# Who rounds and splits the weight sums of a seven-product down projection: moving pieces between VectorE, GpSimd and ScalarE

## The chip, the cores and the metric

The kernel runs on one core of a Trainium2 chip. The metric is the device time of one execution in microseconds (us); the kernel before was timed three times, at 1731.69, 1734.19 and 1735.16 us (median 1734.19). The engines are called by the names of the profile: PE is TensorE (matmuls), PEld its weight loads, DVE is VectorE, ACT is ScalarE, POOL is GpSimd, SP issues most transfers.

## The reference, cut to what matters

A two-layer encoder step over 576 tokens (512 of a prompt, 64 of a running stream) of width 1024. Layer 0 mixes tokens by a state-space scan, layer 1 by a chunked gating MLP. After each mixer stand a LayerNorm, a squared-ReLU MLP and another LayerNorm. The change touches the MLP and the LayerNorm in front of it alone:

```
def layer_norm(x, g, b):
    mu = mean(x); var = mean((x - mu)**2)
    return (x - mu) * rsqrt(var + 1e-5) * g + b

def sq_relu_ffn(x, w1, w2):           # w1 1024 x 4096, w2 4096 x 1024
    return square(relu(x @ w1)) @ w2

x = layer_norm(ALPHA * x + mixer(x), ln1_g, ln1_b)
x = layer_norm(ALPHA * x + sq_relu_ffn(x, w1, w2), ln2_g, ln2_b)
```

All of it is fp32.

## The kernel before

**Products in three parts.** PE takes operands that are rounded to a shorter form of fp32 (fp32r). To keep accuracy, every operand is split into a rounded part and a low part (the value minus its rounded part), and every product is three matmuls: high by high, high by low, low by high. So each weight has to be rounded (`wh`) and subtracted (`wl`) before PE may use it. Activations are held transposed, 128 features by 576 tokens, in two halves of 288.

**Weight units.** Weights stream from HBM in units of 128 x 1024, into a ring of four places (`wraw`, over which `wl` is written, and `wh`). SP loads unit u once unit u - 4 is through. Within the MLP, POOL rounds and subtracts each unit (`split`, lines 624 to 627), outside it ACT and DVE do it. PE works a unit of an up projection off as 48 matmuls (line 762).

**The MLP of one layer.** The hidden width of 4096 is cut into four chunks c = 0 to 3 of four steps i; an up step has two units (j = 0, 1). `FFN_STEPS` gives the order: the steps of chunk 0, the first step of chunk 1, the down block of chunk 0, the other steps of chunk 1, the first of chunk 2, the down block of chunk 1, and so on. PE runs on the un-normalised x; the LayerNorm is applied behind the product. For each up unit ACT copies two columns (`cd`, 1519), DVE forms mean*c - product (`ta`, 2219), which frees the unit's PSUM banks (`slot_evac`), then multiplies it by `rstd` (2222), and ACT takes ReLU (1521), the square (1524) and the rounded square (1530). DVE and ACT then make the low parts and, in chunks 0 to 2, sums of hidden tiles (2233 to 2245, 1535). In chunk 0 DVE and ACT normalise the eight residual tiles besides (2227, 2230, 1541).

**A down block.** The down blocks of chunks 0 to 2 use seven products for a two by two block of weights and hidden tiles where plain multiplication has eight. A block has four *pairs* p of units a and b. DVE makes the weight sums of a pair (`weight_sums`: s1 = a21 + a22, s2 = s1 - a11, a21 := a11 - a21 in place, s4 = a12 - s2; lines 2274 to 2282). ACT rounds unit a, the three sums and the two halves of b (`weight_sums_hi`, 1550 to 1558); POOL makes the seven low parts of 128 x 512 (`split_sums`, 644). PE then runs 84 matmuls (line 816) in four groups of 24, 24, 24 and 12 (`sum_products`, below G1 to G4), and each group has its own waits: for banks that DVE must have emptied (`slot_evac`, `st_acc`) and for low parts (`ws_lo`, `w_ready`). DVE adds the products into the result r as they come (`down_pair`: *second* 2294 behind G1, *upper* 2299 and *dsum* 2305 behind G2, *lower* 2318 behind G3, *last* 2320 behind G4) and prepares the next pair's sums between these. In the block of chunk 2 it also folds the accumulated first product in (2309 to 2314). The first pair of a block is prepared during the up step before the block, and there its bank pairs are those of that step's two units. Chunk 3 is done with eight plain products.

Each engine runs its own instruction list strictly in order; semaphores alone order the engines against each other.

Of the kernel before, what the change touches and what calls it, by code (L numbers as in the profile page):

```python
# [617 lines left out]
def pool_program(pool, m, A):  # L618
# [20 lines left out]
    def split_sums(q, u):  # L639

        a, b = u % RING, (u + 1) % RING

# [4 lines left out]
        pool.wait_ge(S.ws_sum, 4 * q + 3)
        low(m.wl[:, a, 0:HALF], m.wraw[:, a, 0:HALF], m.wh[:, a, 0:HALF]).then_inc(S.ws_lo, 1)
        n = weight_sum(q, 0)
        pool.wait_ge(S.ws_hi, 4 * q + 1)  # L650
        low(m.sum_l[n][:, :], m.sum_s[n][:, :], m.sum_h[n][:, :]).then_inc(S.ws_lo, 1)
        pool.wait_ge(S.ws_hi, 4 * q + 2)
        low(m.wl[:, b, 0:HALF], m.wraw[:, b, 0:HALF], m.wh[:, b, 0:HALF]).then_inc(S.ws_lo, 1)
        n = weight_sum(q, 1)
        pool.wait_ge(S.ws_sum, 4 * q + 4)
        pool.wait_ge(S.ws_hi, 4 * q + 3)
        low(m.sum_l[n][:, :], m.sum_s[n][:, :], m.sum_h[n][:, :]).then_inc(S.ws_lo, 1)
        low(m.wl[:, a, HALF:UNIT], m.wraw[:, a, HALF:UNIT], m.wh[:, a, HALF:UNIT]).then_inc(S.w_ready, 1)
        n = weight_sum(q, 2)
        pool.wait_ge(S.ws_hi, 4 * q + 4)  # L660
        low(m.sum_l[n][:, :], m.sum_s[n][:, :], m.sum_h[n][:, :]).then_inc(S.ws_lo, 1)
        pool.wait_ge(S.w_hi, u + 2)
        low(m.wl[:, b, HALF:UNIT], m.wraw[:, b, HALF:UNIT], m.wh[:, b, HALF:UNIT]).then_inc(S.w_ready, 1)
# [1977 lines left out]
```

## Time and profile before

| | |
|---|---|
| median of three runs | 1734.19 us |
| the profiled execution | 1734.18 us, its span 1732.5 us |
| PE busy | 1652.2 us (95%) |
| DVE busy | 1214.6 us (70%) |
| POOL busy | 784.4 us (45%) |
| ACT busy | 636.7 us (37%) |
| share of the chain that ended last | PE 72%, DVE 15%, ACT 6% |
| granted PE clock, mean | 0.985 of full speed |

Times inside the trace count from the start of the span. The first layer's MLP stands at about 511 to 955 us, with its down blocks from 591.85, 695.98 and 799.75 us; the second layer's stands 768 us later (blocks from 1359.96, 1464.06 and 1567.90 us). A busy PE is not a PE at its peak: what shows is the idle time before an instruction and who ended it, which stands in square brackets in a timeline and behind the second bar in a list of groups. A "PEclk" of 1.00 is the 2.4 GHz level, 0.50 the 1.2 GHz level.

### The profile page before, as it was taken

To read this page: it belongs to the slowest core of one execution; us is meant where nothing else is said; L and a number is where in the kernel's file an instruction comes from. 1 tells how busy PE (TensorE), PEld (TensorE's weight loads), DVE (VectorE), ACT (ScalarE), POOL (GpSimd) and SP (SyncE) were. 2 spreads that over 40 slices of the span, in tenths; PEclk is the share of its full clock that TensorE was granted. 3 is DMA by queue.
4 is the path that set the end of the run, shared out by engine and by line. 5 is a ranking of instruction groups with operands and counts; after the bars stand their busy time and mean duration, and the time that the engine had idled before them with its cause. 6 is when DMAs were issued, how large, how long until landed. Compare 5 with 4: busy or idle time off the path is not lost.

```text
span 1732.5 us, 30250 instructions
## 1 busy us (share of the span) xinstructions
PE 1652.2 (95%) x11954; PEld 1606.5 (93%) x11954; DVE 1214.6 (70%) x2016; ACT 636.7 (37%) x1051; POOL 784.4 (45%) x601
## 2 busy tenths in 40 slices
PE   9999999999998899898899999999998899997996
PEld 9999999999998899898899788999998899997996
DVE  7789999998658767757548724964368857667546
ACT  4465555555223524424132502210134514233125
POOL 0000000000666383874756355555554584856753
PEclk9999999999999999999999999999999999998998
DMA  5223333332222122222223322222221222322222
GB/s 196 92 74 109 98 99 109 98 95 68 91 74 74 62 91 80 83 88 62 75 75 95 122 85 86 92 79 74 76 83 62 66 93 74 94 79 72 74 86 68
DMA packets 44482, 149.54 MB, mean 86 GB/s; under 512 B 5057, under 2 KB 10817, under 8 KB 43073
## 3 DMA queue, kind: packets, MB, share of 16 engines
q1 hardware_dynamic: 37888, 129.98, 23.5%
q10 hardware_dynamic: 6464, 17.74, 3.3%
q8 instruction: 93, 1.52, 0.4%
q14 instruction: 37, 0.30, 0.1%
HBM read 142.55 MB, written 5.15 MB: 85 GB/s over the span
## 4 chain that ended last, share of the span: by engine, by line
PE 72%; DVE 15%; ACT 6%; issue 3%; POOL 2%; DMA 2%; ACTq 0%; DVEq 0%; SPq 0%; POOLq 0%
PE ps L762 43%; PE ps L816 10%; PE ps L1095 5%; DVE ta L2222 2%; DVE ta L2219 2%; ACT ta L1521 2%; PE ps L748 2%; PE ps L749 2%; PE ps L750 2%; DVE hid_l L2233 2%; DMA wraw<-wstream 2%; PE ps L800 1%; ACT hq L1524 1%; DVE hid_s L2243 1%; PE ps L996 1%
## 5 line engine op out<-in xcount | busy, mean ns | idle before, releaser
L762 PE MATMUL ps<-xh,wh 128*128 128x288 f32 x1888 | 411.7, 299 | 13.9 <-DVE ta L2219 12.7
L762 PE MATMUL ps<-xl,wh 128*128 128x288 f32 x1888 | 408.8, 298 | 0.0
L762 PE MATMUL ps<-xh,wl 128*128 128x288 f32 x1888 | 408.0, 298 | 0.0
L624 POOL TENSOR_TENSOR tick<-tick 128x1 f32<-128x1 f32 x136 | 43.1, 317 | 697.2 <-DVE wl L1687 428.4
L627 POOL TENSOR_TENSOR wl<-wraw,wh 128x1024 fp32r<-128x1024 f32 x136 | 341.7, 2512 | 11.3
L762 PEld LDWEIGHTS ps<-xh,wh 128*128 128x128 f32 x1888 | 306.5, 191 | 16.4 <-issue 16.3
L762 PEld LDWEIGHTS ps<-xh,wl 128*128 128x128 f32 x1888 | 307.9, 190 | 0.0
L762 PEld LDWEIGHTS ps<-xl,wh 128*128 128x128 f32 x1888 | 306.7, 190 | 0.0
L644 POOL TENSOR_TENSOR wl<-wraw,wh 128x512 fp32r<-128x512 f32 x96 | 133.1, 1386 | 177.3 <-ACT wh L1550 129.2
L762 PE MATMUL ps<-h,wh 128*128 128x288 f32 x1088 | 190.5, 297 | 0.0
L816 PE MATMUL ps<-hid_h,wh 128*128 128x288 f32 x384 | 119.1, 310 | 48.2 <-POOL sum_l L644 26.0
L762 PEld LDWEIGHTS ps<-h,wh 128*128 128x128 f32 x1088 | 159.7, 189 | 0.7 <-issue 0.4
L625 POOL TENSOR_SCALAR wh<-wraw 128x1024 fp32r<-128x1024 f32 x136 | 151.4, 1113 | 0.0
L2219 DVE SCALAR_TENSOR_TENSOR ta<-mean,cd,ps 128x576 f32<-128x576 f32 x64 | 51.9, 811 | 113.1 <-ACT cd L1519 113.1
L816 PEld LDWEIGHTS ps<-hid_h,wh 128*128 128x128 f32 x384 | 75.1, 196 | 54.7 <-issue 26.6
L762 PE MATMUL ps<-h,wl 128*128 128x288 f32 x544 | 116.5, 296 | 0.0
L816 PE MATMUL ps<-hid_l,wh 128*128 128x288 f32 x384 | 116.0, 302 | 0.0
L816 PE MATMUL ps<-hid_h,wl 128*128 128x288 f32 x384 | 115.9, 302 | 0.0
L644 POOL TENSOR_TENSOR sum_l<-sum_s,sum_h 128x512 fp32r<-128x512 f32 x72 | 114.6, 1591 | 0.0
L1521 ACT ACTIVATE ta<-ta,cd 128x576 f32<-128x576 f32 x64 | 49.8, 778 | 153.4 <-DVE ta L2222 153.4
L816 PE MATMUL ps<-hid_h,sum_h 128*128 128x288 f32 x288 | 87.7, 305 | 0.0
L762 PEld LDWEIGHTS ps<-h,wl 128*128 128x128 f32 x544 | 87.5, 189 | 0.0
(314 smaller groups left out, 3395.5 us busy)
## 6 DMA issues: line engine op xcount, KB each, us to landing
wraw<-wstream SPq DMA_DIRECT2D x240, 512.0 KB, 3.5
acb<-acum_scratch ACTq DMA_DIRECT2D x8, 1152.0 KB, 6.1
out_y<-r SPq DMA_DIRECT2D x8, 288.0 KB, 2.2
xr<-x ACTq DMA_DIRECT2D x4, 288.0 KB, 6.4
xr<-x SPq DMA_DIRECT2D x4, 288.0 KB, 6.3
hs<-ssm_in ACTq DMA_DIRECT2D x8, 128.0 KB, 6.1
out_ssm_s<-hsn ACTq DMA_DIRECT2D x8, 128.0 KB, 6.5
out_ssm_p<-hp ACTq DMA_DIRECT2D x8, 128.0 KB, 1.9
```

Source lines behind the costliest of these rows:

```text
L624: pool.tensor_tensor(m.tick[:, 1:2], m.tick[:, 0:1], m.tick[:, 0:1], ALU.add)
L625: pool.tensor_scalar(m.wh[:, s], m.wraw[:, s], 1.0, 1.0, ALU.mult, ALU.mult).then_inc(S.w_hi, 1)
L627: pool.tensor_tensor(m.wl[:, s], m.wraw[:, s], m.wh[:, s], ALU.subtract).then_inc(S.w_ready, 1)
L644: return pool.tensor_tensor(out, of, rounded, ALU.subtract)
L748: mm(out, w_hi, x[0], start=start, stop=False)
L749: mm(out, w_hi, x[1], start=False, stop=False)
L750: return mm(out, w_lo, x[0], start=False, stop=stop)
L762: last = mm(m.ps[:, 2 * s + h, 0:moving.shape[-1]], part, moving, start=(k, n) == (0, 0), stop=(k, n) == (KT - 1, 2))
L816: return mm(bank, w, hidden_place(m, c, i, part == 1)[:, x], start=start and (i, part) == (0, 0), stop=stop and (i, part) == (3, 2))
L1095: return mm(m.ps[0:n, V_BANK[t], :], x[:, k, t * P:t * P + n], w[:, s, kk * 512:kk * 512 + 512], start=(k, part) == (0, 0), stop=(k, part) ...
L1521: f(m.ta[:, j], m.ta[:, j], ACT.Relu, bias=m.cd[:, j, 1:2], scale=-1.0).then_inc(S.rl_ready, 1)
L2219: stt(halves(ta), m.mean[:, :, :], m.cd[:, j, 0:1], bank_pair(m, u % 2), ALU.mult, ALU.subtract).then_inc(m.slot_evac[u % 2], 1)
```

## The change

Four things, all in the MLP of both layers:

1. In the down blocks POOL makes only three of a pair's seven low parts (both halves of a, the second half of b; `direct_lows`). DVE makes the other four (`sum_low`: of the three sums and of the first half of b), and PE waits for them by `ws_lo`, for POOL's first by the new `wd_lo`.
2. In the up steps POOL no longer rounds; ACT does (`weight_hi`, one 128 x 1024 copy), two units ahead, in front of `hidden_unit`. POOL's low part of a unit is made in two halves (`lows`).
3. For the LayerNorm in front of each MLP, ACT writes rstd into PSUM (banks 4 to 6, columns from 288), and DVE writes mean*rstd into PSUM beside it. The multiplications and subtractions that use them read one operand from PSUM. The pairs' accumulators go to banks 7, 6, 5, 4, with a wait on PE in pair 1.
4. Order: at a step before a block, DVE makes the first pair's sums and low parts, and ACT their roundings, before the step's first unit is normalised; before, they stood behind it. ACT rounds both of a pair's plain pieces first.

```diff
+    def direct_lows(q, u):
         a, b = u % RING, (u + 1) % RING
+        pool.wait_ge(S.w_hi, u + 2)
+        pool.wait_ge(S.ws_sum, 4 * q + 3)
+        low(m.wl[:, a, 0:HALF], m.wraw[:, a, 0:HALF], m.wh[:, a, 0:HALF]).then_inc(S.wd_lo, 1)
+        pool.wait_ge(S.ws_sum, 4 * q + 4)
+        low(m.wl[:, a, HALF:UNIT], m.wraw[:, a, HALF:UNIT], m.wh[:, a, HALF:UNIT]).then_inc(S.w_ready, 1)
+        low(m.wl[:, b, HALF:UNIT], m.wraw[:, b, HALF:UNIT], m.wh[:, b, HALF:UNIT]).then_inc(S.w_ready, 1)
+    def lows(u):
+        s = u % RING
         pool.wait_ge(S.w_hi, u + 1)
+        low(m.wl[:, s, 0:HALF], m.wraw[:, s, 0:HALF], m.wh[:, s, 0:HALF])
+        low(m.wl[:, s, HALF:UNIT], m.wraw[:, s, HALF:UNIT], m.wh[:, s, HALF:UNIT]).then_inc(S.w_ready, 1)
...
+        if p == 1:
+            pe.wait_ge(S.t_ready, 2 * hidden_pair(layer, c + 1, 0) + 2)
         pe.wait_ge(m.slot_evac[s0], slot_turn(u))
-        pe.wait_ge(S.ws_lo, 5 * q + 2)
+        pe.wait_ge(S.wd_lo, q + 1)
+        pe.wait_ge(S.ws_lo, 4 * q + 1)
...
+            f(rstd_in_psum(m), thirds(m.msq[:, :, :].rearrange("p h t -> p (h t)")), ACT.Exp, scale=-0.5
+              ).then_inc(S.d_dev, 1)
...
             if kind == "up":
-                hidden_unit(layer, c, i, 0, u0)
-                if i == 0 and c > 0:
-                    weight_sums_hi(pair_of(layer, c - 1, 0), u0 + DOWN_AT[c - 1])
-                hidden_unit(layer, c, i, 1, u0)
+                for j in range(2):
+                    at = UP_AT[c, i] + j
+                    if at + 2 in ups:
+                        weight_hi(u0 + at + 2)
+                    elif i == 0 and c > 0 and j == 0:
+                        weight_sums_hi(pair_of(layer, c - 1, 0), u0 + DOWN_AT[c - 1])
+                    hidden_unit(layer, c, i, j, u0)
...
-        tt(halves(ta), halves(ta), m.rstd[:, :, :], ALU.mult).then_inc(S.t_ready, 1)
+        tt(thirds(ta), thirds(ta), rstd_in_psum(m), ALU.mult).then_inc(S.t_ready, 1)
...
+    def sum_low(q, u, j):
+        dve.wait_ge(S.ws_hi, 4 * q + (1, 3, 4, 2)[j])
+        if j == 3:
+            b = (u + 1) % RING
+            out, of, rounded = m.wl[:, b, 0:HALF], m.wraw[:, b, 0:HALF], m.wh[:, b, 0:HALF]
+        else:
+            n = weight_sum(q, j)
+            out, of, rounded = m.sum_l[n][:, :], m.sum_s[n][:, :], m.sum_h[n][:, :]
+        tt(out, of, rounded, ALU.subtract).then_inc(S.ws_lo, 1)
...
             weight_sums(q + 1, u + 2, 0)
+            sum_low(q + 1, u + 2, 0)
...
+        if p < 3:
+            sum_low(q + 1, u + 2, 3)
+            sum_low(q + 1, u + 2, 1)
         dve.wait_ge(S.gemm_done, u + 1)
...
         tt(lower, bank_pair(m, s0), lower, ALU.add).then_inc(m.slot_evac[s0], 1)
+        if p < 3:
+            sum_low(q + 1, u + 2, 2)
...
+                if i == 0 and c > 0:
+                    q, u = pair_of(layer, c - 1, 0), u0 + DOWN_AT[c - 1]
+                    for which in range(2):
+                        weight_sums(q, u, which)
+                    for j in (0, 3, 1, 2):
+                        sum_low(q, u, j)
                 normalized(layer, c, i, 0, u0)
-                if i == 0 and c > 0:
-                    for which in range(2):
-                        weight_sums(pair_of(layer, c - 1, 0), u0 + DOWN_AT[c - 1], which)
```

First place, DVE in the up step before the block of chunk 1. Before: `sum_s` are the weight sums, `ta` the normalisation of the step's two units.

```order
L2233 TENSOR_TENSOR hid_l_119<-hid_s_124,hid_h_114 128x1152 [waits hid_sum_hi]
L2219 SCALAR_TENSOR_TENSOR ta<-mean,cd,ps 128x576 [waits hid_hi,cd_ready]
L2222 TENSOR_TENSOR ta<-ta,rstd 128x576 [waits slot_evac1]
L2274 TENSOR_TENSOR sum_s_137<-wraw 128x512 [waits gemm_done,w_in0,w_in3]
L2277 TENSOR_TENSOR sum_s_138<-sum_s_137,wraw 128x512 [waits ws_sum,st_done]
L2278 TENSOR_TENSOR wraw<-wraw 128x512
L2282 TENSOR_TENSOR sum_s_139<-wraw,sum_s_138 128x512 [waits ws_sum,st_done]
L2219 SCALAR_TENSOR_TENSOR ta<-mean,cd,ps 128x576 [waits hid_hi,cd_ready]
```

After, at the same place (lines have other numbers, `sum_l` and `wl` are the low parts):

```order
L2260 TENSOR_TENSOR hid_l_119<-hid_s_124,hid_h_114 128x1152 [waits hid_sum_hi]
L2301 TENSOR_TENSOR sum_s_137<-wraw 128x512 [waits gemm_done,w_in0,w_in3]
L2304 TENSOR_TENSOR sum_s_138<-sum_s_137,wraw 128x512 [waits ws_sum,st_done]
L2305 TENSOR_TENSOR wraw<-wraw 128x512
L2309 TENSOR_TENSOR sum_s_139<-wraw,sum_s_138 128x512 [waits ws_sum,st_done]
L2320 TENSOR_TENSOR sum_l_133<-sum_s_137,sum_h_129 128x512 [waits ws_hi]
L2320 TENSOR_TENSOR wl<-wraw,wh 128x512 [waits ws_hi]
L2320 TENSOR_TENSOR sum_l_134<-sum_s_138,sum_h_130 128x512 [waits ws_hi]
L2320 TENSOR_TENSOR sum_l_135<-sum_s_139,sum_h_131 128x512 [waits ws_hi]
L2246 SCALAR_TENSOR_TENSOR ta<-mean,cd,ps 128x576 [waits hid_hi,cd_ready]
```

Eight instructions now stand ahead of the one that frees the first unit's banks, where none of them stood before.

Second place, DVE in one pair of the block of chunk 1, before:

```order
L2294 TENSOR_TENSOR r<-ps,r 128x2x288 [waits st_done,slot_evac0,rn_ready]
L2274 TENSOR_TENSOR sum_s_140<-wraw 128x512 [waits gemm_done,w_in2,w_in1]
L2277 TENSOR_TENSOR sum_s_137<-sum_s_140,wraw 128x512 [waits ws_sum,st_done]
L2278 TENSOR_TENSOR wraw<-wraw 128x512
L2299 TENSOR_TENSOR r<-ps,r 128x576 [waits st_acc,st_done]
L2282 TENSOR_TENSOR sum_s_138<-wraw,sum_s_137 128x512 [waits ws_sum,st_done]
L2305 TENSOR_TENSOR dsum<-ps,dsum 128x288
L2318 TENSOR_TENSOR r<-ps,r 128x576 [waits gemm_done]
L2320 TENSOR_TENSOR r<-ps,r 128x288 [waits gemm_done]
```

And after (2332 is *second*, 2338 *upper*, 2360 *lower*, 2364 *last*):

```order
L2332 TENSOR_TENSOR r<-ps,r 128x2x288 [waits st_done,slot_evac0,rn_ready]
L2301 TENSOR_TENSOR sum_s_140<-wraw 128x512 [waits gemm_done,w_in2,w_in1]
L2304 TENSOR_TENSOR sum_s_137<-sum_s_140,wraw 128x512 [waits ws_sum,st_done]
L2305 TENSOR_TENSOR wraw<-wraw 128x512
L2320 TENSOR_TENSOR sum_l_136<-sum_s_140,sum_h_132 128x512 [waits ws_hi]
L2338 TENSOR_TENSOR r<-ps,r 128x576 [waits st_acc,st_done]
L2309 TENSOR_TENSOR sum_s_138<-wraw,sum_s_137 128x512 [waits ws_sum,st_done]
L2344 TENSOR_TENSOR dsum<-ps,dsum 128x288
L2320 TENSOR_TENSOR wl<-wraw,wh 128x512 [waits ws_hi]
L2320 TENSOR_TENSOR sum_l_133<-sum_s_137,sum_h_129 128x512 [waits ws_hi]
L2360 TENSOR_TENSOR r<-ps,r 128x576 [waits gemm_done]
L2320 TENSOR_TENSOR sum_l_134<-sum_s_138,sum_h_130 128x512 [waits ws_hi]
```

Three of DVE's four new low parts stand ahead of *lower*, which frees the banks of the next pair's G1; the fourth stands behind it.

## Rows read from the trace of the kernel before

**Rows 1.** Groups by line: name, form, count | busy us, mean ns | idle before.

```profile
L816 PE MATMUL ps<-hid_h,wh 128*128 128x288 f32 x384 | 119.1, 310 | 48.2 <-POOL sum_l L644 26.0 <-DVE r L2318 15.2 <-DVE r L2294 6.8
...
L2222 DVE TENSOR_TENSOR ta<-ta,rstd 128x576 f32<-128x576 f32 x64 | 69.0, 1078 | 2.2
...
L1550 ACT ACTIVATE wh<-wraw 128x1024 fp32r<-128x1024 f32 x24 | 25.2, 1048 | 22.6 <-DMA wraw<-wstream 22.6
...
L2227 DVE TENSOR_TENSOR r<-r,rstd 128x576 f32<-128x576 f32 x16 | 25.1, 1567 | 0.0
...
L1558 ACT ACTIVATE wh<-wraw 128x512 fp32r<-128x512 f32 x24 | 14.8, 615 | 0.0
```

**Rows 2.** Timeline of PE, chunk 0: start, duration us, engine, operation, idle before.

```profile
540.04 0.37 PE L762 MATMUL ps<-xh,wh 128*128 128x288 f32 x1 [0.88 <-DVE ta L2219]
...
558.73 0.58 PE L762 MATMUL ps<-xh,wh 128*128 128x288 f32 x1 [5.62 <-DVE ta L2219]
...
591.85 0.58 PE L816 MATMUL ps<-hid_h,wh 128*128 128x288 f32 x1 [4.60 <-POOL sum_l L644]
...
629.64 0.37 PE L816 MATMUL ps<-hid_h,wh 128*128 128x288 f32 x1
```

**Rows 3.** Timeline of PE, block of chunk 1: starts of pairs 0, 1, 3.

```profile
695.98 0.37 PE L816 MATMUL ps<-hid_h,wh 128*128 128x288 f32 x1 [3.57 <-POOL sum_l L644]
...
707.51 0.37 PE L816 MATMUL ps<-hid_h,wh 128*128 128x288 f32 x1 [0.18 <-POOL sum_l L644]
...
733.31 0.37 PE L816 MATMUL ps<-hid_h,wh 128*128 128x288 f32 x1 [0.15 <-POOL sum_l L644]
```

**Rows 4.** Timeline of PE, block of chunk 2: pairs 0, 1, 3, next unit.

```profile
799.75 0.37 PE L816 MATMUL ps<-hid_h,wh 128*128 128x288 f32 x1 [3.68 <-POOL sum_l L644]
...
815.66 0.40 PE L816 MATMUL ps<-hid_h,wh 128*128 128x288 f32 x1 [3.02 <-DVE r L2318]
...
846.02 0.41 PE L816 MATMUL ps<-hid_h,wh 128*128 128x288 f32 x1 [2.28 <-DVE r L2318]
...
858.01 0.37 PE L762 MATMUL ps<-xh,wh 128*128 128x288 f32 x1 [0.60 <-DVE r L2318]
```

**Rows 5.** Busy time in stretches: window, its us, PE, PEld, DVE, ACT, POOL, PEclk.

```profile
800.00:803.40 3.40, 3.40 (x16) 3.40 (x16) 1.43 (x2) 1.87 (x3) 3.40 (x3) 0.51 0.00 0
...
846.00:849.40 3.40, 3.38 (x25) 3.38 (x26) 0.33 (x1) 0.00 (x0) 3.40 (x5) 1.00 0.32 117
```

**Rows 6.** Timeline of DVE and POOL, pair 0 of chunk 1.

```profile
700.20 1.71 DVE L2274 TENSOR_TENSOR sum_s<-wraw 128x512 f32<-128x512 f32 x1
702.01 1.61 DVE L2277 TENSOR_TENSOR sum_s<-sum_s,wraw 128x512 f32<-128x512 f32 x1
...
701.31 1.76 POOL L644 TENSOR_TENSOR wl<-wraw,wh 128x512 fp32r<-128x512 f32 x1
```

**Rows 7.** Timeline of DVE and POOL, pair 1 of chunk 1.

```profile
715.31 0.75 DVE L2294 TENSOR_TENSOR r<-ps,r 128x576 f32<-128x576 f32 x1
715.98 0.68 DVE L2274 TENSOR_TENSOR sum_s<-wraw 128x512 f32<-128x512 f32 x1
...
718.64 1.41 DVE L2282 TENSOR_TENSOR sum_s<-wraw,sum_s 128x512 f32<-128x512 f32 x1
...
718.20 1.30 POOL L644 TENSOR_TENSOR wl<-wraw,wh 128x512 fp32r<-128x512 f32 x1 [3.43 <-DVE wraw L2278]
```

**Rows 8.** Timeline of ACT and DVE, the two units of an up step, chunk 1.

```profile
676.47 0.15 ACT L1519 ACTIVATE cd<-ps 128x2 f32<-128x2 f32 x1
...
681.24 0.15 ACT L1519 ACTIVATE cd<-ps 128x2 f32<-128x2 f32 x1
...
684.47 0.67 ACT L1530 ACTIVATE hid_h<-ta 128x576 fp32r<-128x576 f32 x1
...
687.45 0.15 ACT L1519 ACTIVATE cd<-ps 128x2 f32<-128x2 f32 x1
...
681.43 0.81 DVE L2219 SCALAR_TENSOR_TENSOR ta<-mean,cd,ps 128x576 f32<-128x576 f32 x1 [1.96 <-ACT cd L1519]
```

More of the change, by code:

```diff
@@ L210, in __init__ @@
         self.ws_lo = sem("ws_lo")
+        self.wd_lo = sem("wd_lo")
         self.st_done = sem("st_done")
@@ L552, in pair_banks, with thirds, rstd_in_psum, scaled_mean_in_psum @@
     s0, s1 = u % 2, (u + 1) % 2
-    return tuple(m.ps[:, n, 0:HT] for n in (2 * s0, 2 * s0 + 1, 2 * s1, 2 * s1 + 1, 4 + p))
+    return tuple(m.ps[:, n, 0:HT] for n in (2 * s0, 2 * s0 + 1, 2 * s1, 2 * s1 + 1, 7 - p))
+def thirds(ap):
+    return ap.rearrange("p (a b) -> p a b", a=3)
+def rstd_in_psum(m):
+    return m.ps[:, 4:7, HT:HT + T // 3]
+def scaled_mean_in_psum(m):
+    return m.ps[:, 4:7, 0:T // 3]
 def spread(ap, n):
@@ L637, in run, with low @@
                 split(4 * i + u, u % RING, 16 * i + 16 * (u // RING + 1))
-    def split_sums(q, u):
+    def low(out, of, rounded):
+        return pool.tensor_tensor(out, of, rounded, ALU.subtract)
+    def direct_lows(q, u):
         a, b = u % RING, (u + 1) % RING
-        def low(out, of, rounded):
-            return pool.tensor_tensor(out, of, rounded, ALU.subtract)
-        pool.wait_ge(S.w_hi, u + 1)
[L647 to L663, printed above, removed]
+        pool.wait_ge(S.w_hi, u + 2)
[6 more added lines that the diff above has]
+        s = u % RING
+        pool.wait_ge(S.w_hi, u + 1)
+        low(m.wl[:, s, 0:HALF], m.wraw[:, s, 0:HALF], m.wh[:, s, 0:HALF])
+        low(m.wl[:, s, HALF:UNIT], m.wraw[:, s, HALF:UNIT], m.wh[:, s, HALF:UNIT]).then_inc(S.w_ready, 1)
     def ffn(layer, u0):
@@ L669, in ffn @@
                 for j in range(2):
-                    split_one(u0 + UP_AT[c, i] + j)
+                    lows(u0 + UP_AT[c, i] + j)
             elif c < 3:
                 for p in range(4):
-                    split_sums(pair_of(layer, c, p), u0 + DOWN_AT[c] + 2 * p)
+                    direct_lows(pair_of(layer, c, p), u0 + DOWN_AT[c] + 2 * p)
             else:
@@ L1433, in layer_norm_deferred @@
         act.wait_ge(S.d_dev, 2 * n + 1)
-        f(m.rstd[:, :, :], m.msq[:, :, :], ACT.Exp, scale=-0.5).then_inc(S.d_dev, 1)
+        if n == 1:
+            f(m.rstd[:, :, :], m.msq[:, :, :], ACT.Exp, scale=-0.5).then_inc(S.d_dev, 1)
+        else:
+            f(rstd_in_psum(m), thirds(m.msq[:, :, :].rearrange("p h t -> p (h t)")), ACT.Exp, scale=-0.5
+              ).then_inc(S.d_dev, 1)
     def early_bias(k):
@@ L1550, in weight_sums_hi @@
         f(m.wh[:, a], m.wraw[:, a], ACT.Copy).then_inc(S.w_hi, 1)
+        act.wait_ge(m.w_in[b], 16 * ((u + 1) // RING + 1))
+        f(m.wh[:, b, HALF:UNIT], m.wraw[:, b, HALF:UNIT], ACT.Copy).then_inc(S.w_hi, 1)
         act.wait_ge(S.ws_sum, 4 * q + 1)
@@ L1557, in weight_sums_hi @@
         f(m.sum_h[n4][:, :], m.sum_s[n4][:, :], ACT.Copy).then_inc(S.ws_hi, 1)
-        f(m.wh[:, b, HALF:UNIT], m.wraw[:, b, HALF:UNIT], ACT.Copy).then_inc(S.w_hi, 1)
     def ffn(layer, u0):
+        ups = {UP_AT[at] + j for at in UP_AT for j in range(2)} - {0, 1, 2, 3}
         for kind, c, i in FFN_STEPS:
             if kind == "up":
-                hidden_unit(layer, c, i, 0, u0)
-                if i == 0 and c > 0:
-                    weight_sums_hi(pair_of(layer, c - 1, 0), u0 + DOWN_AT[c - 1])
-                hidden_unit(layer, c, i, 1, u0)
+                for j in range(2):
[5 more added lines that the diff above has]
+                    hidden_unit(layer, c, i, j, u0)
                 if c < 3 and not (i == 0 and c > 0):
@@ L1576, in ffn @@
                         hidden_sums_hi(layer, c + 1, 0)
+                for j in range(2):
+                    weight_hi(u0 + DOWN_AT[c] + 8 + j)
     act.wait_ge(S.tail_out, 16)
@@ L2107, in layer_norm @@
         dve.wait_ge(S.d_dev, 2 * n + 2)
-        tt(m.mr[:, :, :], m.mean[:, :, :], m.rstd[:, :, :], ALU.mult).then_inc(S.d_mr, 1)
+        if n == 1:
+            tt(m.mr[:, :, :], m.mean[:, :, :], m.rstd[:, :, :], ALU.mult).then_inc(S.d_mr, 1)
+        else:
+            tt(scaled_mean_in_psum(m), thirds(m.mean[:, :, :].rearrange("p h t -> p (h t)")), rstd_in_psum(m), ALU.mult
+               ).then_inc(S.d_mr, 1)
     def early_gate_first(k):
```

11 lines of the change are left out of this document (6 added, 5 removed).

## The prediction

> **What bounds the kernel now.** I read the page first (PE 95% busy, and 72% of the chain that ended last), then the groups by line, to see where PE stands idle, then PE's timeline at the starts of pairs, then DVE and POOL side by side within pairs. In the MLPs PE waits in two places. At the down blocks the first matmul of a group waits 48.2 us in all, for POOL's low parts and for DVE's additions [rows 1]. In the up steps of chunk 0 it waits 0.88 and 5.62 us for the normalisation [rows 2]. A pair's 84 matmuls take 11.1 to 11.4 us when nothing is late (25 start in 3.40 us at the full clock [rows 5]; the last pair of chunk 2 takes 858.01 - 846.02 - 0.60 = 11.4 [rows 4]). The other distances are longer: in chunk 1, 11.5 for pair 0 and 25.8 for pairs 1 and 2 together [rows 3]; in chunk 2, 15.9 and 30.4 [rows 4]; in chunk 0, 37.8 for the three [rows 2].
>
> What is late in a pair is an argument between DVE and POOL. A DVE sum of two SBUF operands takes 0.68 us alone, and 1.41 us when POOL is at work on one of its pieces, which takes 1.30 [rows 7]. Where both have work queued they take turns: DVE's sum lasts 1.71, POOL's next piece 1.76, DVE's next sum 1.61, each having waited for the other [rows 6]. DVE's additions from PSUM are not held up (0.75 [rows 7]).
>
> In one sentence by itself: the Trainium skill (SBUF — State Buffer, section on SBUF's two separate sides) says that DVE with two SBUF inputs and GpSimd share a port pair under an exclusive lock, and that whichever starts first keeps it for its whole instruction. These rows agree with that; the page leaves open who goes first when both wait, and on that a rival below hangs.
>
> **The change, part by part, for one MLP.** The second layer's repeats the first, so the sum is doubled.
>
> *Pairs 1 and 2 of a block.* Let a pair start at 0. G1 is through at 3.2 us, and *second* starts at about 3.5. DVE instructions then follow each other every 0.6 to 0.7 us ([rows 7], 715.31 to 715.98). In the new order: s1 at 4.2, s2 5.0, a21 5.6, the first low part 6.2, *upper* 6.8, s4 7.5, *dsum* 8.1, two low parts at 8.5 and 9.1, *lower* at 9.7, done at 10.5. Without POOL this would just fit into 11.1. But POOL's three pieces fall exactly there. Its first starts 0.15 us behind a21 ([rows 7], 718.20), waits for DVE's first low part, and then holds up s4 by 0.65. Its second waits for s4, starts while DVE does *dsum*, and holds up the next low part by 1.1. Its third follows at once, takes its turn, and holds up the last one by 1.25. *Lower* ends at 13.2 to 13.5 and the next pair starts at 13.4. That makes 26.9 for pairs 1 and 2 of chunks 0 and 1, against 25.8 in chunk 1: +1.1. Two bounds: 22.4 if no piece collides, 29 if *last* and the hidden sums behind it don't fit into DVE's wait for the next G1 (from 14.1 to 16.9 by this count). In chunk 2 three or four folds more stand before the low parts; by the same count a pair takes 14.7, and 15.9 where the clock has fallen, against 15.2: between -1.1 and +1.4 for the two, I take +0.6.
>
> *Pair 0.* The first bank pair of G1 becomes free only with the first unit's normalisation, and ACT works off the step's second unit before it rounds pair 1's sums. From the normalisation that starts the pair: its multiplication (0.76 alone), then 1.96 us until the second unit's normalisation [rows 8], its multiplication, ReLU, squares: ACT leaves that unit 3.9 us behind its cd (684.47 + 0.67 - 681.24 [rows 8]), at 6.3. Then 1.05 for a, 0.6 for b's half, 0.6 for s1 [rows 1]: only at 8.5 could the first low part start, 2.3 us later than in a later pair; a POOL piece that starts at 8.1 takes it to 9.3. *Lower* ends at 15.8, the next pair starts at 16.0. Before: 11.5 in chunk 1, so +4.5. In chunk 2 the folds make it 17.2 against 15.9: +1.3. In chunk 0 one residual tile on ACT comes on top (0.8, between the 0.615 and 1.048 of the copies [rows 1]): 16.8, and with pairs 1 and 2 43.7 against 37.8: +5.9. Bounds: 13.2 without any collision, 17.5 with the slow clock on the path.
>
> *Pair 3* prepares nothing and stays; the clock may add up to 1.5 in chunk 2 (below). I take +0.5.
>
> *Start of a block.* Before, from the point where ACT is through with the hidden sums (687.45) to the first matmul (695.98) are 8.5 us [rows 3, 8]. After: what is left of DVE's hidden low part 1.5, four sums 2.7, four low parts at 0.6, three POOL pieces in turn with them 3.8, the normalisation 0.81, 0.15 to PE: 11.3. So +2.6 to +2.8 at each of three blocks, +7.9. If nothing collided it would be 7.5 (-1.0 each).
>
> *Up steps.* The multiplications by rstd leave the shared port. In chunk 0, 8 residual multiplications come down from 1.57 to 0.75: 6.5 us; 10 of the gates' from 1.08 to 0.76: 3.2 [rows 1]. ACT gains a rounding of 1.05 per unit; of a step's two, one runs beside DVE's last hidden low part, the other lengthens the chain: 3 x 1.05 = 3.1 in chunk 0. So the chain comes out 6.6 us earlier. In chunks 1 and 2 an up step's chain is 687.45 - 676.47 = 11.0 us without POOL [rows 8], with a rounding 12.0, below the 12.7 of two units' 96 matmuls: PE bounds it, and the lag that POOL causes before, 1.4 us, goes: -2.8. Together -9.4 (bounds -13, if POOL's halved pieces hold up nothing else, and -3, if ACT's late roundings make POOL's `lows` the wait in place of the gate).
>
> *At nothing:* the wait on PE in pair 1 (by the count above its event lies some 11 us back), ACT's writing to PSUM, SP's list (unchanged; loads hang on `gemm_done` as before). Were DVE slower from three PSUM banks than from two, each 0.1 us on the 40 such instructions of a layer that lie on the chain would cost 4 us per layer; that form is in no row.
>
> **The sum.** Per layer: -9.4 (up steps) + 7.9 (starts) + 5.9 (chunk 0) + 4.5 + 1.1 (chunk 1) + 1.3 + 0.6 + 0.5 (chunk 2) = +12.4. One us of that I take off because the clock's losses in chunk 0's steps (558.73 [rows 2]) get fewer: +11.4, doubled +23. The profiled execution took 1734.18, its median is the same: **1757 us**, slower. With the bounds the same case runs from 1738 to 1777.
>
> **The rivals.**
>
> *The engine that streams keeps the port (faster).* If DVE's low parts, once begun, ran through ahead of a waiting POOL piece, the last two collisions would fall out of the sum: 2.5 us at each of three starts, 1.25 in each of nine pairs, 18.8 per layer, 37 in all: 1757 - 37 = 1720. It decides from one piece saved per pair on. By the page's rule alone, first come, it is possible; [rows 6] speak against it, with three turns in a row.
>
> *No collision at all (faster).* If POOL's pieces all fell into DVE's waits: 3.8 at each start, 2.9 in each pair 0, 2.3 in each other, 34 per layer: 1689. A sum at 1.41 in [rows 7] is against it.
>
> *The clock falls in the stalled pairs too (slower still).* In 800.0 to 803.4, behind an idle time of 3.68, the clock stood at 0.51 and 16 matmuls started in place of 25; in 846.0 to 849.4, behind 2.28, it stood at 1.00 [rows 4, 5]. The new pairs leave gaps of 2.3 to 3.6. If each cost 1.2 to 1.5 us more, 6 pairs per layer would give +16: 1773.
>
> *The terms cancel (no change).* The up steps' gain is nearer to its bound and the starts' loss is half: 1734.
>
> **Chances.** The forecast 0.56, clock 0.10, streaming 0.18, no collision 0.08, cancelling 0.08. Range 1713 to 1776: it leaves out the no-collision end and little above. A measurement of this kernel can tell about 0.2% (3.5 us) from no change. Slower takes the first two, 0.66; same 0.06; faster 0.28, with part of the cancelling case on either side.
>
> **What would show it.** In the profile after: starts of pairs 13.4 us apart in chunks 0 and 1, with the next pair's first matmul released by *lower*; pair 0 at 16; DVE low parts of which two in a pair last 1.2 to 1.9 instead of 0.68; the idle time ahead of a block 4.7 us or more and ended by the first unit's `ta`; no stall of 5.6 us in chunk 0's steps; the multiplication by rstd at 0.76 throughout. The forecast is wrong if pairs stand 12 us apart or less, or if a block's first matmul waits under 3 us.

## The result, and the profile after

The changed kernel takes **1744.72 us** (median of four runs, 1743.97 to 1746.70) against 1733.29 for the kernel before beside it (four runs): ratio 1.0067, 95% interval 1.005 to 1.0085. It is slower by 11.4 us. The prediction said slower by 23 (1757, range 1713 to 1776): the side and the range held, the mechanism for the most part, and the size was twice too large. The profiled execution has a span of 1742.2 us (1732.5 before) and a mean granted clock of 0.981 (0.985).

The groups by line first, which answer to [rows 1]. The line numbers have moved: 825 are the down products, 2249 and 2257 the multiplications by rstd, 2320 DVE's new low parts.

```profile
L825 PE MATMUL ps<-hid_h,wh 128*128 128x288 f32 x384 | 121.2, 316 | 68.4 <-issue 32.1 <-DVE r L2360 22.7 <-DVE ta L2246 13.6
...
L2320 DVE TENSOR_TENSOR sum_l<-sum_s,sum_h 128x512 fp32r<-128x512 f32 x72 | 75.1, 1050 | 0.9 <-ACT sum_h L1570 0.9
...
L2249 DVE TENSOR_TENSOR ta<-ta,ps 128x576 f32<-128x576 f32 x64 | 48.2, 754 | 2.2
...
L2320 DVE TENSOR_TENSOR wl<-wraw,wh 128x512 fp32r<-128x512 f32 x24 | 34.2, 1423 | 0.0
...
L2257 DVE TENSOR_TENSOR r<-r,ps 128x576 f32<-128x576 f32 x16 | 12.1, 754 | 1.7
```

The wait ahead of the blocks' first products rose from 48.2 to 68.4 us, and the releasers that are named are now DVE's *lower* (2360) and the first unit's `ta` (2246), where POOL's low parts stood before. "issue" are waits that the profile gives no releaser for; by their times they too end behind `ta` or *lower* (below). The multiplications take 754 ns in place of 1078 and 1567. The new low parts last 1.05 and 1.42 us on average, against 0.68 alone.

Next PE's timeline of the first layer, as in [rows 2 to 4]: start, duration, operation, idle time before. The rows are the only long wait in chunk 0's steps, then starts of pairs in the three blocks.

```profile
565.74 0.40 PE L771 MATMUL ps<-xh,wh 128*128 128x288 f32 x1 [0.84 <-POOL wl L655]
...
585.63 0.58 PE L825 MATMUL ps<-hid_h,wh 128*128 128x288 f32 x1 [6.79 <-DVE ta L2246]
601.92 0.37 PE L825 MATMUL ps<-hid_h,wh 128*128 128x288 f32 x1 [2.85 <-issue]
...
627.82 0.40 PE L825 MATMUL ps<-hid_h,wh 128*128 128x288 f32 x1 [1.51 <-DVE r L2360]
694.62 0.58 PE L825 MATMUL ps<-hid_h,wh 128*128 128x288 f32 x1 [4.00 <-issue]
709.75 0.37 PE L825 MATMUL ps<-hid_h,wh 128*128 128x288 f32 x1 [1.64 <-issue]
722.69 0.40 PE L825 MATMUL ps<-hid_h,wh 128*128 128x288 f32 x1 [1.56 <-DVE r L2360]
735.66 0.40 PE L825 MATMUL ps<-hid_h,wh 128*128 128x288 f32 x1 [1.55 <-DVE r L2360]
802.43 0.58 PE L825 MATMUL ps<-hid_h,wh 128*128 128x288 f32 x1 [3.99 <-issue]
...
850.06 0.61 PE L825 MATMUL ps<-hid_h,wh 128*128 128x288 f32 x1 [2.58 <-DVE r L2360]
```

The stall of 5.62 us in chunk 0's steps is gone, and the first block starts 6.2 us earlier than before. From there the time is given back: pairs 1 and 2 of chunks 0 and 1 take 12.9 to 13.0 us each (12.97 from 722.69 to 735.66), pair 0 takes 15.1 us in chunk 1 and 16.3 in chunk 0, and each start waits 4.0 to 6.8.

Now DVE and POOL in pair 1 of chunk 1, which answers to [rows 7]. A row of several like instructions in a run has its count behind the x.

```profile
717.24 1.12 DVE L2309 TENSOR_TENSOR sum_s<-wraw,sum_s 128x512 f32<-128x512 f32 x1
718.28 0.45 DVE L2344 TENSOR_TENSOR dsum<-ps,dsum 128x288 f32<-128x288 f32 x1
718.65 1.62 DVE L2320 TENSOR_TENSOR wl<-wraw,wh 128x512 fp32r<-128x512 f32 x1
720.20 1.77 DVE L2320 TENSOR_TENSOR sum_l<-sum_s,sum_h 128x512 fp32r<-128x512 f32 x1
721.89 0.74 DVE L2360 TENSOR_TENSOR r<-ps,r 128x576 f32<-128x576 f32 x1
...
716.20 1.61 POOL L655 TENSOR_TENSOR wl<-wraw,wh 128x512 fp32r<-128x512 f32 x1 [7.76 <-DVE wraw L2305]
718.44 2.98 POOL L655 TENSOR_TENSOR wl<-wraw,wh 128x512 fp32r<-128x512 f32 x2 [0.63 <-DVE sum_s L2309]
```

These are the three collisions that the prediction named: s4 (2309), the low part behind *dsum* and the one behind it, each against one of POOL's pieces, with *lower* (2360) last. PE starts the next pair 0.8 us after *lower* begins (722.69).

And the start of that block, DVE and then POOL:

```profile
688.05 1.79 DVE L2320 TENSOR_TENSOR sum_l<-sum_s,sum_h 128x512 fp32r<-128x512 f32 x1
689.76 1.76 DVE L2320 TENSOR_TENSOR wl<-wraw,wh 128x512 fp32r<-128x512 f32 x1
691.45 2.35 DVE L2320 TENSOR_TENSOR sum_l<-sum_s,sum_h 128x512 fp32r<-128x512 f32 x2
693.71 0.80 DVE L2246 SCALAR_TENSOR_TENSOR ta<-mean,cd,ps 128x576 f32<-128x576 f32 x1
...
687.67 4.97 POOL L655 TENSOR_TENSOR wl<-wraw,wh 128x512 fp32r<-128x512 f32 x3 [8.04 <-DVE wraw L2305]
```

Three low parts take turns with three pieces, at 1.7 us a turn; the fourth is free, and only then comes the normalisation that PE waits for (it ends at 694.51, PE starts at 694.62).

### The profile page after: what moved, and what is told of

It reads as the page before. It is cut to its first block, busy times and chain, and to the rows that moved or that the text cites. A ratio compares the mean times of both kernels' runs of the same rounds, so it can differ in the third digit from the quotient of the medians.

```text
span 1742.2 us, 30294 instructions
## 1 busy us (share of the span) xinstructions
PE 1654.9 (95%) x11954; PEld 1611.0 (92%) x11954; DVE 1205.3 (69%) x2112; ACT 693.6 (40%) x1107; POOL 577.6 (33%) x449
## 4 chain that ended last, share of the span: by engine, by line
PE 79%; DVE 13%; issue 4%; ACT 3%; DMA 0%; ACTq 0%; DVEq 0%
PE ps L771 51%; PE ps L825 9%; PE ps L1107 5%; DVE sum_l L2320 2%; PE ps L757 2%; PE ps L758 2%; PE ps L759 2%; PE ps L809 1%; DVE wl L2320 1%; PE ps L1008 1%; PE ps L991 1%; DVE sum_s L2309 1%; DVE ta L2246 1%; PE ps L1179 1%; ACT ta L1537 1%
## 5 line engine op out<-in xcount | busy, mean ns | idle before, releaser
L655 POOL TENSOR_TENSOR wl<-wraw,wh 128x512 fp32r<-128x512 f32 x184 | 254.7, 1404 | 485.4 <-ACT wh L1221 253.4
L639 POOL TENSOR_TENSOR tick<-tick 128x1 f32<-128x1 f32 x80 | 24.2, 303 | 610.3 <-DVE wl L1710 428.3
L642 POOL TENSOR_TENSOR wl<-wraw,wh 128x1024 fp32r<-128x1024 f32 x80 | 200.8, 2510 | 6.7
L825 PE MATMUL ps<-hid_h,wh 128*128 128x288 f32 x384 | 121.2, 316 | 68.4 <-issue 32.1
L1221 ACT ACTIVATE wh<-wraw 128x1024 fp32r<-128x1024 f32 x111 | 117.1, 1055 | 115.4 <-DMA wraw<-wstream 115.1
L825 PEld LDWEIGHTS ps<-hid_h,wh 128*128 128x128 f32 x384 | 77.3, 201 | 73.8 <-issue 48.2
L825 PE MATMUL ps<-hid_l,sum_h 128*128 128x288 f32 x288 | 89.6, 311 | 0.0
L825 PE MATMUL ps<-hid_h,sum_l 128*128 128x288 f32 x288 | 89.3, 310 | 0.0
```

The costliest lines, as they stand in the source:

```text
L642: pool.tensor_tensor(m.wl[:, s], m.wraw[:, s], m.wh[:, s], ALU.subtract).then_inc(S.w_ready, 1)
L825: return mm(bank, w, hidden_place(m, c, i, part == 1)[:, x], start=start and (i, part) == (0, 0), stop=stop and (i, part) == (3, 2))
L1221: f(m.wh[:, u % RING], m.wraw[:, u % RING], ACT.Copy).then_inc(S.w_hi, 1)
```

## The experiments

Each run was timed beside the kernel before on the same chip (medians 1733.3 to 1735.3). Theory: what is lost sits in DVE's in-order list, where the instructions that PE waits for stand behind low parts that POOL's pieces hold up.

**1. *Lower* first.**

```diff
-        if p < 3:
-            sum_low(q + 1, u + 2, 3)
-            sum_low(q + 1, u + 2, 1)
         dve.wait_ge(S.gemm_done, u + 1)
...
         tt(lower, bank_pair(m, s0), lower, ALU.add)...
         if p < 3:
+            sum_low(q + 1, u + 2, 3)
+            sum_low(q + 1, u + 2, 1)
             sum_low(q + 1, u + 2, 2)
```

> The changed kernel, with *lower* put in front of the two low parts (3 and 1) that VectorE does ahead of it in each pair; nothing else moves. Theory (the loss sits in VectorE's list: *lower* and the normalisation stand behind low parts that GpSimd's pieces hold up): pairs 1 and 2, now 12.95 us apart, come down to about 11.4, those of chunk 2 from 15.4 to about 14, pair 0 stays at about 15 because its low parts start late; total about 1717 (1710 to 1727). Rival (ScalarE's late rounding of the sums is what holds a pair, and not VectorE's list): the pairs stay at 12.9 and the total at 1745.

Measured: **1709.46 us**, ratio 0.9858 (0.9843 to 0.9873). Pairs 1 and 2 of chunk 1 stand 11.7 and 11.6 apart, those of chunk 2 13.0. Pair 0 of chunk 1 took 12.7 where 15 was expected, since its late low parts no longer stood ahead of its own *lower*; with chunk 2's pairs at 13.0 for the 14 expected, this is the gain beyond the forecast. DVE in chunk 1, then in chunk 2:

```profile
712.77 0.74 DVE L2357 TENSOR_TENSOR r<-ps,r 128x576 f32<-128x576 f32 x1
713.43 0.97 DVE L2320 TENSOR_TENSOR wl<-wraw,wh 128x512 fp32r<-128x512 f32 x1
714.32 1.78 DVE L2320 TENSOR_TENSOR sum_l<-sum_s,sum_h 128x512 fp32r<-128x512 f32 x1
...
817.73 1.84 DVE L2353 TENSOR_TENSOR r<-r,dsum 128x576 f32<-128x576 f32 x1
819.67 0.76 DVE L2357 TENSOR_TENSOR r<-ps,r 128x576 f32<-128x576 f32 x1
```

The low parts are still held up (0.97, 1.78), but behind *lower* (2357), where PE does not wait for them. So ScalarE's rounding is not what PE waits for in these pairs. In chunk 2 the third piece holds up a fold of two SBUF operands (2353, 1.84) ahead of *lower*, as it does in the changed kernel.

**2. The order at the start.**

```diff
-                    for j in (0, 3, 1, 2):
-                        sum_low(q, u, j)
+                    sum_low(q, u, 0)
                 normalized(layer, c, i, 0, u0)
+                if i == 0 and c > 0:
+                    sum_low(q, u, 3)
+                    sum_low(q, u, 1)
...
                 normalized(layer, c, i, 1, u0)
+                if i == 0 and c > 0:
+                    sum_low(q, u, 2)
```

> The changed kernel; in the step ahead of a down block, VectorE does the two units' normalisations between the low parts (sums, low part 0, first unit, low parts 3 and 1, second unit, low part 2) and not behind all four. Theory: the block's first matmul waits about 2 us less at each of three starts per layer (7.1, 4.3 and 4.3 become about 5, 2.3 and 2.3), so 12 us less in all, 1733 (1726 to 1740). Rival (the start waits for ScalarE's squares and roundings and not for the multiplication that VectorE does late): the stalls stay above 4 us and the total at 1745.

Measured: **1729.42 us**, ratio 0.9976 (0.9967 to 0.9985), as expected in total but not in its parts. PE, starts of pairs 0 and 1 of chunk 1; DVE's first low part in pair 0; and busy times behind the start of pair 1 (window, its us, then PE, PEld, DVE, ACT, POOL with their counts, clock, and what DMA moved):

```profile
689.61 0.37 PE L825 MATMUL ps<-hid_h,wh 128*128 128x288 f32 x1
...
704.96 0.50 PE L825 MATMUL ps<-hid_h,wh 128*128 128x288 f32 x1 [3.01 <-issue]
...
697.98 1.37 DVE L2320 TENSOR_TENSOR sum_l<-sum_s,sum_h 128x512 fp32r<-128x512 f32 x1 [0.86 <-ACT sum_h L1570]
...
704.96:708.36 3.40, 3.40 (x14) 3.40 (x15) 3.33 (x7) 0.84 (x1) 0.00 (x0) 0.51 0.15 60
```

The wait of 4.00 us at the start is gone altogether (2 were expected). Pair 0 takes as long as in the changed kernel (15.35 for 15.13): DVE's first low part for the next pair comes 8.4 us after the start in both (697.98 here, where it waits for ACT's rounding, and 702.99 there). So PE, which had no idle time ahead of pair 0 and ran it at the upper clock level, waits longer ahead of pair 1 (3.01 against 1.64). Behind that wait the clock stands at the 1.2 GHz level, and pair 1 takes 14.46 us in place of 12.94. Of the 4 us won at this start, 1.7 are lost again.

**3. rstd and scaled mean in PSUM alone**, on the kernel before.

```diff
-        tt(halves(ta), halves(ta), m.rstd[:, :, :], ALU.mult).then_inc(S.t_ready, 1)
+        tt(thirds(ta), thirds(ta), rstd_in_psum(m), ALU.mult).then_inc(S.t_ready, 1)
```

> The kernel before, with rstd and the scaled mean in PSUM alone (part three of the change); seven-product pairs, low parts and ScalarE's order as before. Theory: the multiplications by rstd fall to 0.75 us, the stall of 5.6 us in chunk 0's steps is mostly gone, the down blocks stay as they were; total about 1720 (1715 to 1727). Rival (the gain in the up steps comes from ScalarE's early rounding and GpSimd's smaller share, and a PSUM operand gains nothing): 1733.

Measured: **1715.41 us**, ratio 0.9900 (0.9884 to 0.9915). The group of the multiplication, and what is left of the stall in chunk 0's steps:

```profile
L2247 DVE TENSOR_TENSOR ta<-ta,ps 128x576 f32<-128x576 f32 x64 | 48.2, 754 | 2.2
```

```profile
555.02 0.38 PE L777 MATMUL ps<-xh,wh 128*128 128x288 f32 x1 [2.97 <-DVE ta L2244]
```

The rival falls: this part alone is worth 18 us.

**4. POOL's pieces made small.**

```diff
-        low(m.wl[:, a, 0:HALF], m.wraw[:, a, 0:HALF], m.wh[:, a, 0:HALF]).then_inc(S.wd_lo, 1)
+        low(m.wl[:, a, 0:32], m.wraw[:, a, 0:32], m.wh[:, a, 0:32]).then_inc(S.wd_lo, 1)
...
-        terms((bank_p, wh_a, wl_a, 0, 0, c == 0, c == 2),
+        terms((bank_p, wh_a, wh_a, 0, 0, c == 0, c == 2),
...
```

> The changed kernel, with GpSimd's three pieces in each down pair cut to 32 of 512 columns (same waits and signals), and TensorE reading the rounded weights where it read the low parts that GpSimd no longer makes: this leaves most of these low parts out of the result, and the number of matmuls is unchanged. Theory (it is the collision with these pieces that makes VectorE's list late): pairs 11.2 to 11.8 us apart, starts of blocks at 1.5 to 2.5 us; total about 1685 (1680 to 1700). Rival (the order of the list or ScalarE alone makes it late, with or without collisions): pairs at 12.5 or more, total 1735 or more.

Measured: **1684.58 us**, ratio 0.9714 (0.9699 to 0.9729), with DVE's order untouched; the kernel leaves out most of the low parts that POOL makes. DVE's low parts:

```profile
L2320 DVE TENSOR_TENSOR sum_l<-sum_s,sum_h 128x512 fp32r<-128x512 f32 x72 | 50.2, 703 | 5.8 <-ACT sum_h L1570 5.8
...
L2320 DVE TENSOR_TENSOR wl<-wraw,wh 128x512 fp32r<-128x512 f32 x24 | 16.7, 697 | 0.0
```

They are back at 0.70 us, and the pairs of chunk 1 at 11.2. The prediction's rival without collisions had come to 1689. The starts of chunks 1 and 2 fell to 0.9 us; that of chunk 0 kept 3.7.

**5. Both orders** (the edits of 1 and 2).

> The changed kernel with both orders of the two runs before: *lower* ahead of the low parts 3 and 1, and the normalisations between the low parts in the step ahead of a block. Theory: the two lists are late in different places, so the gains add up for the most part: the starts give 4 us each at six blocks (24 us) and pair 0 gives a few back, since the second unit's normalisation then runs inside it: 1690 (1683 to 1700). Rival (in pair 0 the one order eats the other's gain, as it did where the starts alone were mended: 4 us less at the start, 1.4 us more at the next pair): 1700 to 1709.

Measured: **1690.87 us**, ratio 0.9754 (0.9740 to 0.9767). The gains add up: 35 and 15 apart, 54 together. The 3 us between 50 and 54 are not clear of the intervals.

**6. Parts two and three without parts one and four.** The edit is the diff's `weight_hi`, `lows` and PSUM operands, on the kernel before:

```diff
-                    split_one(u0 + UP_AT[c, i] + j)
+                    lows(u0 + UP_AT[c, i] + j)
...
+                    if at + 2 in ups:
+                        weight_hi(u0 + at + 2)
```

> The kernel before with parts two and three of the change (ScalarE rounds ahead in the up steps and GpSimd does the low parts in halves there; rstd and scaled mean in PSUM), down blocks as before. Theory: the 3.3 us that TensorE still waits in the steps of chunk 0 with part three alone goes, twice: 1709 (1703 to 1715). Rival (ScalarE's roundings lengthen the chain of a step by as much as GpSimd's smaller share shortens it): 1715 to 1720.

Measured: **1706.51 us**, ratio 0.9842 (0.9829 to 0.9856). Starts of the first two blocks on PE, then busy times in chunk 0's steps (columns as in run 2), of this run and then of the kernel before:

```profile
583.35 0.58 PE L839 MATMUL ps<-hid_h,wh 128*128 128x288 f32 x1 [4.57 <-POOL sum_l L659]
685.55 0.37 PE L839 MATMUL ps<-hid_h,wh 128*128 128x288 f32 x1 [1.97 <-POOL sum_l L659]
```

```profile
520.00:558.00 38.00, 38.00 (x286) 37.94 (x285) 25.10 (x36) 23.11 (x36) 10.19 (x8) 1.00 0.26 84
```

```profile
520.00:558.00 38.00, 32.24 (x240) 31.79 (x238) 30.74 (x29) 15.45 (x25) 23.00 (x17) 1.00 0.26 84
```

ACT takes 7.7 us more in these 38 (23.11 for 15.45; four roundings are 4.2 of them, the rest is more units worked off) and PE is never idle: the roundings lie in ACT's waits. The first block starts 8.5 us earlier than before, 2.3 more than with part three alone (585.65).

**7. All but part two.** The edit puts `split_one` back for `lows` and takes `weight_hi` out.

> The changed kernel without part two: in the up steps GpSimd rounds and subtracts whole weights again, ScalarE does not round ahead. Theory: the down blocks stay late as they are, and the up steps lose a few us: 1748 (1744 to 1756). Rival (ScalarE's roundings ahead are what makes the starts of blocks late): starts shorter by 2 us each, 1735 or less.

Measured: **1754.16 us**, ratio 1.0116 (1.0100 to 1.0131). The starts of chunks 1 and 2 get longer (5.5 for 4.0), and not 2 us shorter; that of chunk 0 gets shorter in the first layer (5.6 for 6.8) and longer in the second (7.6 for 6.9). With the total this rules out the rival. Chunk 1:

```profile
699.86 0.58 PE L825 MATMUL ps<-hid_h,wh 128*128 128x288 f32 x1 [5.53 <-DVE ta L2242]
```

So part two is worth 8.9 us (run 3 to run 6) without part one and 9.4 with it, part three 18.3, and parts one and four together cost 38 (run 6 to the changed kernel, 1706.51 to 1744.72) or 39 (run 3 to run 7). These shares simply add. No run has part one without part four, the order at the start, so their shares of the 38 are not known. With *lower* and the normalisations moved (run 5) the same low parts on DVE are a gain of 16 over run 6.

**8. The fold behind *lower***, on run 5.

```diff
-            tt(upper, upper, repeat(d, 2), ALU.add).then_inc(S.st_fold, 1)
...
-            dve.wait_ge(S.st_fold, folds + 4)
+            dve.wait_ge(S.st_fold, folds + 3)
         tt(lower, bank_pair(m, s0), lower, ALU.add)...
...
+        if c == 2:
+            tt(upper, upper, repeat(d, 2), ALU.add).then_inc(S.st_fold, 1)
...
+        if c == 2:
+            dve.wait_ge(S.st_fold, folds + 4)
```

> As the run with both orders, and in chunk 2 the fold of dsum into *upper* (an addition of two SBUF operands, which lasts 1.8 us there instead of 0.7 because GpSimd's third piece holds it up) comes behind *lower* and two low parts. Theory: the 1.9 us that TensorE still waits ahead of each later pair of chunk 2 goes, six times: 11 us below the run with both orders, about 1679 (1672 to 1690). Rival (the wait passes on to the other folds or to *last*): 0 to 4 us below it.

Measured: **1678.83 us**, ratio 0.9683 (0.9670 to 0.9697). The wait ahead of first products, and the fold (2361) in its new place:

```profile
L825 PE MATMUL ps<-hid_h,wh 128*128 128x288 f32 x384 | 118.9, 310 | 16.4 <-DVE ta L2246 6.4 <-issue 3.2 <-DVE r L2356 2.3
```

```profile
806.60 0.76 DVE L2356 TENSOR_TENSOR r<-ps,r 128x576 f32<-128x576 f32 x1
807.28 0.90 DVE L2320 TENSOR_TENSOR wl<-wraw,wh 128x512 fp32r<-128x512 f32 x1
...
808.71 0.74 DVE L2361 TENSOR_TENSOR r<-r,dsum 128x576 f32<-128x576 f32 x1
```

Of the 68.4 us of the changed kernel 16.4 are left, and the fold takes 0.74 where it took 1.84.

**9 and 10. POOL's pieces halved once more**, in the changed kernel and in run 8.

```diff
-        low(m.wl[:, a, 0:HALF], ...).then_inc(S.wd_lo, 1)
+        low(m.wl[:, a, 0:HALF // 2], ...)
+        low(m.wl[:, a, HALF // 2:HALF], ...).then_inc(S.wd_lo, 1)
...
```

> The changed kernel with each of GpSimd's three pieces of a down pair (512 columns) cut into two of 256, the signal on the second; VectorE's order unchanged. Theory (VectorE and GpSimd take strict turns, so a held-up instruction pays for what is left of one piece): each of the three collisions of a pair costs about 0.6 us instead of 0.8, a later pair falls from 12.95 to about 12.2, a start by about 0.5; total about 1730 (1722 to 1738). Rival (pieces that follow each other at once keep the port together, or VectorE waits for GpSimd's whole work): pairs at 12.9 or longer, 1743 or more.

> The same halving of GpSimd's pieces in the fastest version so far (both orders and the late fold). Theory: there hardly any held-up instruction stands ahead of one that TensorE waits for (16.4 us of idle time ahead of the blocks' first products in all), so less than 3 us: 1676 to 1681. Rival (GpSimd's work itself is late there, and more pieces with more turns make it later): 1683 or more.

Measured: **1715.14 us**, ratio 0.9886 (0.9871 to 0.9901), and **1672.05 us**, ratio 0.9639 (0.9626 to 0.9652), the fastest of all. Both gained more than expected and lie outside their ranges (run 9's four times lie between 1714.4 and 1721.6, and its profiled one at the upper end). Run 10's gain over run 8 sits in the pairs, about 1 us in pairs 0 to 2 of each block of the first layer. DVE in pair 1 of chunk 1 of run 9 (2312 is s4, 2363 *lower*), then POOL:

```profile
710.45 0.68 DVE L2312 TENSOR_TENSOR sum_s<-wraw,sum_s 128x512 f32<-128x512 f32 x1
...
711.42 0.86 DVE L2323 TENSOR_TENSOR wl<-wraw,wh 128x512 fp32r<-128x512 f32 x1
712.21 1.22 DVE L2323 TENSOR_TENSOR sum_l<-sum_s,sum_h 128x512 fp32r<-128x512 f32 x1
713.35 0.74 DVE L2363 TENSOR_TENSOR r<-ps,r 128x576 f32<-128x576 f32 x1
...
709.41 6.44 POOL L655 TENSOR_TENSOR wl<-wraw,wh 128x256 fp32r<-128x256 f32 x6 [6.41 <-DVE wraw L2308]
```

The six pieces follow each other without a gap, and a held-up instruction of DVE gets in between two of them: a turn takes 1.14 us (712.21 to 713.35), not 1.69. So strict turns are shown, and streaming pieces do not keep the port. I had counted 0.6 for each of three collisions. In fact s4 meets none (0.68), and the two others cost 0.2 and 0.5.

## Why the prediction was right in direction and twice too large

The terms for one MLP against the first layer's, in us. Run 6 parts the up steps' gain from the cost of the starts: the first block starts at 591.85 before, 583.35 in run 6 and 585.63 after, and from a block's last pair to the next block's first matmul are 66.3 and 66.4 us before, 64.8 and 65.0 in run 6, 66.8 and 66.8 after.

| term | predicted | measured |
|---|---|---|
| up steps, with 1.0 for the clock | -9.4 - 1.0 | -8.5 - 1.6 - 1.5 = -11.6 |
| starts of blocks | +7.9 | +2.3 + 2.0 + 1.8 = +6.1 |
| chunk 0, pairs 0 to 2 | +5.9 | 42.19 - 37.79 = +4.4 |
| chunk 1, pairs 0 to 2 | +4.5 + 1.1 | 41.04 - 37.33 = +3.7 |
| chunk 2, pairs 0 to 2 | +1.3 + 0.6 | 47.63 - 46.27 = +1.4 |
| pair 3 of chunk 2, to the next unit | +0.5 | 12.54 - 11.99 = +0.6 |
| sum | +11.4 | +4.6 |

The sum is the delay of the first unit behind the third block, 862.60 for 858.01. At the same point of the second layer it is 9.9 (1635.96 for 1626.11); the spans differ by 9.7 and the medians by 11.4.

*Right:* where PE waits, for whom, and which instructions collide within a later pair. Run 1 shows that *lower* stood behind held-up low parts, run 2 that the first normalisation did, run 4 that the collisions make these parts late, run 3 that the multiplications are held up no longer and that this was worth it. Of the signs given, one was missed in part: the idle time ahead of a block was 6.8 us once, but 4.0 twice, where 4.7 or more was forecast.

*The step that failed* is the price of the collisions, and in pair 0 their number: 5.7 of the 6.8 us that are missing in the first layer, 1.8 at the starts and 3.9 in the pairs. Counted for a later pair: 0.65 + 1.1 + 1.25 = 3.0. Measured by the starts of DVE's instructions, over a pitch of 0.6: 717.24 to 718.28 +0.43, 718.65 to 720.20 +0.95, 720.20 to 721.89 +1.09, together 2.47. Hence 12.95 between pairs where I had 13.4. At a start, 688.05 to 693.71 are 5.66 for four low parts, 3.3 over 4 x 0.6, where I had counted 3.8. I had let a held-up instruction begin afresh at the end of POOL's piece. It ends 0.55 behind it (720.20 + 1.77 against 718.44 + 2.98), 0.13 sooner than 0.68. In pair 0 one counted collision did not come: POOL's first piece was to start at 8.1, ahead of DVE's first low part, and to hold that up until 9.3. In chunk 1, whose pair 0 starts at 694.62:

```profile
702.99 0.68 DVE L2320 TENSOR_TENSOR sum_l<-sum_s,sum_h 128x512 fp32r<-128x512 f32 x1
...
703.22 1.61 POOL L655 TENSOR_TENSOR wl<-wraw,wh 128x512 fp32r<-128x512 f32 x1 [10.58 <-DVE wraw L2305]
```

The low part starts 8.4 us after the pair (8.5 counted), and POOL's piece 0.2 behind it, as in the two other blocks. So pair 0 takes 15.1 us for the 16.0 counted.

*A step whose mechanism was wrong,* though with the clock's term it leaves a difference of only 0.9 in chunk 0's steps: "ACT gains a rounding of 1.05 per unit; of a step's two, one runs beside DVE's last hidden low part, the other lengthens the chain: 3 x 1.05 = 3.1 in chunk 0". With part two the first block started 2.3 us earlier than without (run 6 against run 3). PE was not idle in the 38 us of run 6 shown above, and POOL, whose pieces hold DVE up, was busy for 10.2 of them where in run 3 it was for 21.9. The term was +3.1, and the net of part two is -2.3; no run has the roundings on ACT without the smaller share of POOL. Most of this was made up for by the other term of the chain: the PSUM operands alone gave 6.2 (585.65 against 591.85) and not the 6.5 + 3.2, with 1.0 for the clock, counted. What still held the chain in run 3 was not settled; with part two, which takes the roundings off POOL, it was gone. That the sum of the two is -8.5 for -7.6 is luck: two errors of opposite sign.

The row that the prediction cites for DVE's additions from PSUM (715.31, 0.75) stands beside an idle POOL and shows nothing on it. The claim holds all the same: in the changed kernel 20 of the 24 *upper* additions (2338) overlap a piece of POOL's, and the longest of these lasts 0.76.

*The clock* cost little. Busy times in stretches of the changed kernel, columns as above:

```profile
694.60:698.00 3.40, 3.38 (x14) 3.40 (x15) 1.45 (x2) 1.85 (x4) 0.00 (x0) 0.50 0.02 5
...
722.70:726.10 3.40, 3.40 (x25) 3.40 (x26) 2.16 (x3) 1.21 (x2) 0.00 (x0) 1.00 0.49 151
...
850.00:853.40 3.40, 3.34 (x15) 3.34 (x16) 0.97 (x3) 1.67 (x2) 2.52 (x2) 0.56 0.27 111
```

Behind the idle time of 4.00 at 694.62 the clock stood at the 1.2 GHz level, and 14 matmuls started in place of 25. This cost pair 0 next to nothing, since run 2, at the upper level there, took 15.35 us for it. In chunk 2 the kernel before had lost clock at the starts of pairs 0 to 2 too (0.51 at pair 0 [rows 5]); new there is pair 3, where the clock stood at 0.56 behind 2.58 us of idle time, for 1.00 before [rows 5]. It took 1.3 us longer from its first to its last matmul, of which 0.6 were left at the next unit, since a wait of 0.60 fell away. The pairs of chunk 1 with 1.6 us of idle time ran at the upper level (722.70). In the second layer one pair of chunk 0 did lose time to it: it started behind 3.44 us of idle time and took 14.45 us. So the +16 of that rival came only in small part.

*The rivals.* "The engine that streams keeps the port" falls by the turns at the start and in run 9. "No collision" is what run 4 made, 1684.6 for the 1689 worked out. "The terms cancel" lay 11 us off, the forecast 12: a rival with a chance of 0.08 came as near as the forecast with 0.56.

Of chunk 0's start 3.7 us remain even without collisions (run 4); what bounds it there was not tried.
